# Prompt attention takes its query tiles in the order 0, 7, 1, 6, 2, 5, 3, 4

## The edit

The units take the query tiles in the order 0, 7, 1, 6, 2, 5, 3, 4, both groups of a tile one after the other as before. Buffers and semaphore counts that went by the tile's number now go by its turn, `u // 2`. The slots of `mx` for the far and edge maxima (1 and 2 of 3) are set to a very small number when the looks of a unit begin, from unit 2 on, since a short unit doesn't write those that the long one before it filled.

```diff
-    units = [(i, g) for i in range(NTI) for g in range(2)]
+    turn_of = (0, 7, 1, 6, 2, 5, 3, 4)
+    units = [(i, g) for i in turn_of for g in range(2)]
...
                 if c == 0:
-                    e.wait_ge(s_ql, i + 1)
+                    e.wait_ge(s_ql, u // 2 + 1)
...
                     for h in range(8):
-                        mm = e.matmul(o[:, 16 * h:16 * h + 16], QA[:, i % 2, h, :].bitcast(F32), kcd[:, h // 4, :], start=True, stop=True)
+                        mm = e.matmul(o[:, 16 * h:16 * h + 16], QA[:, u // 2 % 2, h, :].bitcast(F32), kcd[:, h // 4, :], start=True, stop=True)
...
-                e.matmul(o, kh[:, z, g, P * j:P * j + P], QA[:, i % 2, 4 * g:4 * g + 4, :].rearrange("p h n -> p (h n)"), start=True, stop=False)
+                e.matmul(o, kh[:, z, g, P * j:P * j + P], QA[:, u // 2 % 2, 4 * g:4 * g + 4, :].rearrange("p h n -> p (h n)"), start=True, stop=False)
...
-            def queries_low(i):
-                e.wait_ge(s_qh, 2 * i + 2)
+            def queries_low(n):
+                i = turn_of[n]
+                e.wait_ge(s_qh, 2 * n + 2)
...
                 b = u % 2
+                if c == 0 and u >= 2:
+                    e.memset(mx[:, b, :, :, 1:3], 3 * NEG)
+                    e.drain()
...
-                    if i >= 2:
-                        e.wait_ge(s_fin, 2 * i - 2)
-                    e.tensor_copy(cT[:, i % 2, :], o[:, 0:P]).then_inc(s_seen, 1)
+                    if u >= 4:
+                        e.wait_ge(s_fin, u - 2)
+                    e.tensor_copy(cT[:, u // 2 % 2, :], o[:, 0:P]).then_inc(s_seen, 1)
...
-                    if k == min(2, n - 1) and g == 0 and i + 1 < NTI:
-                        queries_low(i + 1)
+                    if k == min(2, n - 1) and g == 0 and u // 2 + 1 < NTI:
+                        queries_low(u // 2 + 1)
...
-            def queries_high(i, pp):
-                if i >= 2:
-                    e.wait_ge(s_sc, gbase[2 * i - 2])
+            def queries_high(n, pp):
+                i = turn_of[n]
+                if n >= 2:
+                    e.wait_ge(s_sc, gbase[2 * n - 2])
...
-                    if k == 0 and g == 1 and i + 1 < NTI:
-                        cmp_exps(i + 1)
-                    if g == 0 and i + 1 < NTI and k < 2:
-                        queries_high(i + 1, 64 * k)
+                    if k == 0 and g == 1 and u // 2 + 1 < NTI:
+                        cmp_exps(u // 2 + 1)
+                    if g == 0 and u // 2 + 1 < NTI and k < 2:
+                        queries_high(u // 2 + 1, 64 * k)
```

More of the change, by code:

```diff
@@ L2065, in look @@
                     for h in range(8):
-                        mm = e.matmul(o[:, 16 * h:16 * h + 16], QA[:, i % 2, h, :].bitcast(F32), kcd[:, h // 4, :], start=True, stop=True)
+                        mm = e.matmul(o[:, 16 * h:16 * h + 16], QA[:, u // 2 % 2, h, :].bitcast(F32), kcd[:, h // 4, :], start=True, stop=True)
                 elif form == "cmpT":
-                    e.wait_ge(s_cp, i + 1)
+                    e.wait_ge(s_cp, u // 2 + 1)
                     mm = e.transpose(o[:, 0:P], sc[:, :, :].rearrange("p h j -> p (h j)"), ident)
@@ L2071, in look @@
                     for a in range(4):
-                        mm = e.matmul(o[:, P * a:P * a + P], QA[:, i % 2, 4 * g + a, :], kh[:, 1, g, P * (i - 4):P * (i - 3)], start=True, stop=True)
+                        mm = e.matmul(o[:, P * a:P * a + P], QA[:, u // 2 % 2, 4 * g + a, :], kh[:, 1, g, P * (i - 4):P * (i - 3)], start=True, stop=True)
                 else:
@@ L2075, in look @@
                     for kind, j, n in pieces:
-                        mm = e.matmul(o[:, at:at + P * n], QA[:, i % 2, 4 * g + a, :], kh[:, KINDS.index(kind), g, P * j:P * j + P * n],
+                        mm = e.matmul(o[:, at:at + P * n], QA[:, u // 2 % 2, 4 * g + a, :], kh[:, KINDS.index(kind), g, P * j:P * j + P * n],
                                       start=True, stop=True)
@@ L2135, in final @@
                         e.matmul(o, O[:, z, 2 * b:2 * b + 2, :].rearrange("p a d -> p (a d)"), ident, start=z == 0, stop=False)
-                    mm = e.matmul(o, vbd[:, P * (2 * g + b):P * (2 * g + b) + P], cT[:, i % 2, :], start=False, stop=True)
+                    mm = e.matmul(o, vbd[:, P * (2 * g + b):P * (2 * g + b) + P], cT[:, u // 2 % 2, :], start=False, stop=True)
                 mm.then_inc(s_fin, 1)
@@ L2163, in _ @@
         def _(e):
-            def queries_low(i):
-                e.wait_ge(s_qh, 2 * i + 2)
+            def queries_low(n):
+                i = turn_of[n]
+                e.wait_ge(s_qh, 2 * n + 2)
                 for pp in (0, 64):
-                    src, at = qT[pp:pp + 64, :, P * i:P * i + P], QA[pp:pp + 64, i % 2, pp // 64::2, :]
-                    mm = e.tensor_tensor(QA[64 - pp:128 - pp, i % 2, pp // 64::2, :], src, at.bitcast(F32), ALU.subtract)
+                    src, at = qT[pp:pp + 64, :, P * i:P * i + P], QA[pp:pp + 64, n % 2, pp // 64::2, :]
+                    mm = e.tensor_tensor(QA[64 - pp:128 - pp, n % 2, pp // 64::2, :], src, at.bitcast(F32), ALU.subtract)
                 mm.then_inc(s_ql, 1)
@@ L2210, in compressed @@
                 i = units[u][0]
-                e.wait_ge(s_ce, i + 1)
+                e.wait_ge(s_ce, u // 2 + 1)
                 e.tensor_reduce(cs[:, :], sc[:, :, :], AX.X, ALU.add)
@@ L2284, in _ @@
         def _(e):
-            def queries_high(i, pp):
-                if i >= 2:
-                    e.wait_ge(s_sc, gbase[2 * i - 2])
-                e.activation(QA[pp:pp + 64, i % 2, pp // 64::2, :], qT[pp:pp + 64, :, P * i:P * i + P], ACT.Copy).then_inc(s_qh, 1)
+            def queries_high(n, pp):
+                i = turn_of[n]
+                if n >= 2:
+                    e.wait_ge(s_sc, gbase[2 * n - 2])
+                e.activation(QA[pp:pp + 64, n % 2, pp // 64::2, :], qT[pp:pp + 64, :, P * i:P * i + P], ACT.Copy).then_inc(s_qh, 1)
             def queries_again(u, pp):
@@ L2326, in evacuate, with cmp_exps @@
                 e.activation(OT[:, z, :], K.ps[0:65, 2 + z, :], ACT.Copy).then_inc(s_evac, 1)
-            def cmp_exps(i):
-                e.wait_ge(s_ca, i + 1)
+            def cmp_exps(n):
+                e.wait_ge(s_ca, n + 1)
                 e.activation(sc[:, :, :], sc[:, :, :], ACT.Exp).then_inc(s_ce, 1)
```

## The computation

```python
Q_BLOCK, WINDOW, N_SEL, CMP_BLOCK = 128, 512, 16, 64

def nsa_query_block(q, qpos, gates, kc, vc, ksb, vsb, kw, vw, kwpos, rel_bias):
    ...
    lc = jnp.einsum('btgnd,bjgd->bgntj', qg, kc).astype(jnp.float32) * scale + bias_c
    pc = masked_softmax(lc, dist_c >= 0)
    o_cmp = jnp.einsum('bgntj,bjgd->btgnd', pc, vc)
    ...
    ls = jnp.einsum('btgnd,bgtsd->bgnts', qg, ks).astype(jnp.float32) * scale + bias_s
    ps = masked_softmax(ls, valid[:, :, None])
    o_slc = jnp.einsum('bgnts,bgtsd->btgnd', ps, vs)
    ...
    mask_w = (dist_w >= 0) & (dist_w < WINDOW) & (kwpos >= 0)[None, :]
    lw = jnp.einsum('btgnd,bsgd->bgnts', qg, kw).astype(jnp.float32) * scale + bias_w
    pw = masked_softmax(lw, mask_w)
    o_win = jnp.einsum('bgnts,bsgd->btgnd', pw, vw)
    o = gt[:, :, 0] * o_cmp + gt[:, :, 1] * o_slc + gt[:, :, 2] * o_win
```

## The kernel as it stood

| | |
|---|---|
| median of 3 runs | 3649.1 us (3646.59 to 3651.74) |
| profiled execution, time | 3645.02 us |
| profiled execution, span | 3643.2 us |
| PE busy in the span | 2954.7 us (81%) |
| DVE busy | 1165.7 us (32%) |
| ACT busy | 744.8 us (20%) |
| mean granted TensorE clock | 0.873 |
| first and last scores of the prompt attention | 1229.0 and 1556.4 us |

### Profiler output for the unedited kernel

The page is one execution under the profiler, slowest core; times in us unless marked ns, Lnnn a source line. Parts: engine busy times, 40 slices in busy tenths (PEclk is TensorE's granted clock), DMA queues, the critical chain, the costliest instruction groups (busy, mean ns, idle before and its releaser), DMA issues. The chain is left out here.

```text
span 3643.2 us, 49560 instructions
## 1 busy us (share of the span) xinstructions
PE 2954.7 (81%) x21778; PEld 2534.4 (70%) x21778; DVE 1165.7 (32%) x2009; ACT 744.8 (20%) x1106; POOL 139.1 (4%) x182
## 2 busy tenths in 40 slices
PE   4896888666793689969689999845767699999998
PEld 2793788544791455546578888843646599999998
DVE  3235444334104456513211111324222422222222
ACT  2113222101111334411111110112121222222222
POOL 0000222000200000011000000000000000000000
PEclk7895989758895699979899999977878799999999
DMA  3400000104302000044521111211021111111111
GB/s 115 153 24 10 3 3 3 15 0 133 49 24 86 1 1 1 1 166 150 211 58 40 39 44 30 94 59 35 1 81 35 41 47 42 46 47 47 47 47 60
DMA packets 175573, 190.27 MB, mean 52 GB/s; under 512 B 17468, under 2 KB 157951, under 8 KB 170126
## 3 DMA queue, kind: packets, MB, share of 16 engines
q1 hardware_dynamic: 165425, 126.05, 11.5%
q0 software_dynamic: 8848, 60.69, 4.7%
q10 hardware_dynamic: 1086, 0.37, 0.0%
HBM read 164.47 MB, written 26.95 MB: 53 GB/s over the span
## 5 line engine op out<-in xcount | busy, mean ns | idle before, releaser
L426 PE MATMUL ps<-xf_h,ff_high 128*128 128x352 f32 x768 | 248.7, 324 | 23.9 <-DVE ff_low L415 23.9
L2998 PE MATMUL ps<-ff_hidden_high,ff_high 128*128 128x352 f32 x768 | 249.2, 324 | 4.8 <-issue 4.8
L3000 PE MATMUL ps<-ff_hidden_high,ff_low 128*128 128x352 f32 x768 | 249.0, 324 | 0.0
L2999 PE MATMUL ps<-ff_hidden_low,ff_high 128*128 128x352 f32 x768 | 249.0, 324 | 0.0
L427 PE MATMUL ps<-xf_l,ff_high 128*128 128x352 f32 x768 | 247.2, 322 | 0.0
L428 PE MATMUL ps<-xf_h,ff_low 128*128 128x352 f32 x768 | 247.1, 322 | 0.0
L426 PE MATMUL ps<-xn_h,pj_high 128*128 128x352 f32 x528 | 174.6, 331 | 48.1 <-DVE pj_low L415 48.1
L426 PE MATMUL ps<-xn_h,me_high 128*128 128x352 f32 x576 | 192.7, 335 | 9.0 <-DVE me_low L415 9.0
L427 PE MATMUL ps<-xn_l,me_high 128*128 128x352 f32 x576 | 185.3, 322 | 0.0
L428 PE MATMUL ps<-xn_h,me_low 128*128 128x352 f32 x576 | 185.1, 321 | 0.0
L427 PE MATMUL ps<-xn_l,pj_high 128*128 128x352 f32 x528 | 173.1, 328 | 0.0
(11 more groups left out here) (646 smaller groups left out, 6169.5 us busy)
## 6 DMA issues: line engine op xcount, KB each, us to landing
ff_raw<-in_w_ff SPq DMA_DIRECT2D x64, 512.0 KB, 4.1
me_raw<-in_w_in SPq DMA_DIRECT2D x24, 512.0 KB
pj_raw<-in_w_in SPq DMA_DIRECT2D x21, 512.0 KB, 4.3
xn_high<-xn_h POOLq DMA_DIRECT2D x1, 4224.0 KB, 14.7
xn_low<-xn_l POOLq DMA_DIRECT2D x1, 4224.0 KB, 24.4
xn_h<-xn_high POOLq DMA_DIRECT2D x1, 4224.0 KB, 13.7
xn_l<-xn_low POOLq DMA_DIRECT2D x1, 4224.0 KB, 23.2
xn_h<-xn_high SPq DMA_DIRECT2D x1, 4224.0 KB, 13.2
```

Of the source, the lines that this page charges most:

```text
L426: e.matmul(o, W.hi[:, z, k, :], rh[:, k, n], start=k == ks[0], stop=False)
L2998: e.matmul(o, W.hi[:, u % NSPL, 2 * k + z, :], hh[:, r, ns], start=k == 0, stop=False)
L2999: e.matmul(o, W.hi[:, u % NSPL, 2 * k + z, :], hl[:, r, ns], start=False, stop=False)
L3000: mm = e.matmul(o, W.lo[:, u % NSPL, 2 * k + z, :], hh[:, r, ns], start=False, stop=k == GB - 1)
```

## A guess before measuring

TensorE was taken to limit long units, and looks that can't be hidden to delay short ones. +16.5 us exposed, some 6 and 4 given back, −3 for the clock, plus memsets: net about +3, 3652 us, range 3641 to 3664.

## On the chip

New time over old: 1.0051, so slower.

| | before | after |
|---|---|---|
| median | 3646.82 us (3644.29 to 3651.74, 6 runs) | 3666.53 us (3661.82 to 3669.71, 6 runs) |
| ratio to before | | 1.0051, 95% interval 1.0038 to 1.0064 |
| span of the profiled execution | 3643.2 us | 3660.8 us |
| prompt attention, first scores to last output copy | 336.7 us | 352.8 us |
| of that, TensorE busy | 297.7 us | 311.1 us |

What follows compares the result with a forecast made beforehand.

Steps and rivals of the forecast that it cites:

- the clock term: Prompt attention: the clock rises sooner behind short tiles, but falls again in tiles 1 and 2; counted as −3 us.
- The exposed looks: Short units of tiles 0, 1, 2 can't hide the further looks of tiles 7, 6, 5: +16.5 us in sum.
- The give-back: Long units of tiles 4 to 6 carry fewer looks: some 6 us of TensorE work and about 4 of gaps off.
- The resets: Memsets of the maxima slots in the prompt attention: fourteen times about 0.1 us.
- The sum: Exposed looks, give-back, clock and memsets of the prompt attention taken together: net about +3 us.
- the strongest way to a faster kernel: Short tiles at full clock between long ones save 10 us or more, exposed looks cost half: about 3640 us.

## Review

### Why the prediction was wrong

Some words first. A unit is one query tile with one group of heads; tiles 0 to 3 make short units, tiles 4 to 7 long ones. The looks of a unit are score products that TensorE makes, while the unit ahead of it runs, so that VectorE can take the maxima from them. The stage is the prompt attention.

The main cause of the 19.7 us between the medians: the short units of group 1 of tiles 0, 1 and 2 now have to carry the 14 looks of tiles 7, 6 and 5 instead of 5, 9 and 9. TensorE thins out while VectorE reduces them, and it is granted its half clock for 69.5 us of the stage instead of 43.1. With 19 looks of tiles 7, 6 and 5 left out in both orders, the changed order cost 6.4 us instead of 19.7. With three unneeded matmuls behind every look in the units of tiles 1 and 2 these ran at full clock and got shorter, 22.5 us instead of 26.7 and 25.3 instead of 27.4, and the kernel 8 us faster. With more such filling in all short units the stage of the changed order was 1.4 us longer than that of the natural one filled in the same way, instead of 16.1 us unfilled.

The prediction said 3652 us, in a range of 3641 to 3664, and the time was 3666.5. It held slower likelier than faster (0.33 against 0.22), which came true, but gave most to a change within 0.2% (0.45), and the range ended below the measured time. It forecast +3 us on a median of three runs, 3649.1 us; measured over six runs on either side it is +19.7 us on 3646.8.

**The step that failed is the clock term, in sign and size.** The prediction counted -3 us: a dense tile follows a short one at once, so the clock rises sooner, and falls again in tiles 1 and 2. The granted clock shows 26.4 us more at half speed in the stage, and the units that carry the looks have more than all of it: 26.1 us instead of 13.1 in tile 0, 13.7 instead of 10.2 in tile 1, 10.2 instead of none in tile 2, 6.8 instead of 3.4 in tile 3.

What a us at half clock costs can be estimated from pairs of kernels. The changed order was 16.1 us longer in the stage than the natural one with 26.4 us more of half clock. With short units filled in both orders it was 1.4 us longer with 11.9 us less. A straight line through these gives (16.1 - 1.4) / (26.4 + 11.9) = 0.38 us for each, so some 10 of the 16.1 us are the clock and some 6 the rest. The natural kernel of the first pair has no resets; with the order 0, 1, 2, 3, 7, 6, 5, 4 in its place, which has them, the changed order is 10.2 us longer with 13.6 us more of half clock, and the line gives 0.35 and some 9 us. This is an estimate, as the filled kernels also have other work and each stage was traced once. The pair without the 19 looks fits it: 9.8 us more of half clock, 2.9 us longer, where 0.38 times 9.8 is 3.7.

The Trainium skill, "TensorE: Matmul & The Clock Gate", section "Terms", puts the penalty at about the throttled time times the share of the clock withheld, here one half. By that rule 26.4 us would cost an estimated 13.2; the pairs above give 9 to 10. That part of the half clock fell where TensorE was waiting for VectorE anyway would explain the difference, but no run shows it apart. Its section "HAM oscillation — how this bites in real kernels" tells of a loop whose waits let the clock fall again and again, there for a DMA. Here the trace shows the like with VectorE as the one waited for: in the unit of tile 1 the clock went from 1.00 to 0.50 while VectorE was busy for 3.6 of 4 us.

**The exposed looks: right in kind, priced too high by themselves.** The prediction held that a short unit can't hide the looks of a long tile, and priced the further looks at 8.5, 5.5 and 2.5 us for tiles 0, 1 and 2. The units got longer by 9.6, 4.5 and 7.3. The first two look well met, but these lengths hold the clock's cost too, while the price for tile 0 was VectorE's own work on nine looks, at its full length (VectorE's busy time in the three units rose by 6.8, 4.5 and 2.6 us). With the short units filled the same further looks cost 3.5, 3.5 and 2.3 us, tile 1 at full clock in both orders, tile 0 with 6.8 us less of half clock in the changed one. Tile 2 was exceeded most: it had no half clock before and got 10.2 us of it. Kept at full clock by the filling it was 25.3 us long, 2.1 less, with 43 matmuls added.

**Tile 3 was left out.** It carries 13 looks of tile 4 and one for the block means as before, and was taken as unchanged. It took 2.1 us more, with 99 matmuls on both sides, at a granted clock of 0.88 instead of 0.93.

**The give-back was right in size, not shown in its parts.** The prediction took 10 us off the long units that carry fewer looks now, 6 of work and 4 of gaps. The units of group 1 of tiles 4 to 7 got shorter by 1.9, 1.9, 4.0 and 1.4 us, 9.2 together. They have 4.1 us less of half clock between them, so by 0.38 us each some 1.6 us of this are the clock.

**The resets were put too low.** Resets of the slots that a short unit leaves unwritten were counted at about 1.4 us. Their busy time is 1.0 us (72 ns each), but VectorE's next instruction comes 0.15 or 0.19 us after a reset starts, which makes 2.3 us in all. In the order 0, 1, 2, 3, 7, 6, 5, 4, with all of them in place, the kernel took 3648.8 us, a ratio of 1.0010 (0.9999 to 1.0020). In its trace the first seven units, whose work and order are those before the change, took 3.3 us more than before; 1.8 of these lie in tile 0, with 5.2 us more at half clock. So the resets are a small part of the loss, but more than nothing.

**The sum was rounded towards no change.** The terms as written, 16.5 - 6 - 4 - 3 + 1.4, give +4.9 and not +3. With the clock at +9 to +10 in place of -3 they give some 17 to 18, and the stages are 16.1 us apart, the spans 17.6. That closeness is partly luck, as the looks and the give-back were both priced high and the resets low.

**What the prediction named as the strongest way to a faster kernel**, short tiles at full clock between long ones, came true in part and was worth nothing: the first unit of tile 1 had no half clock any more where it had 1.5 us, and took 13.55 us instead of 13.50.

What stays open: how the 9.6 us of tile 0 divide. Its unit starts at half clock in both orders, and no run had it at full clock throughout. With the short units filled it was 3.5 us longer in the changed order, but with 3.4 us at half clock against 10.2. And with the same five looks it was 19.9 us long in the one trace before the change and 21.7 in three later kernels, with 13.1 and 18.3 us at half clock; whether the resets or chance did this isn't shown.

### What to carry to other kernels

In a software pipeline where one unit does the preparation of the next, what mattered here was not how long and short units alternate but who carries whose preparation. So sort such that a short unit is not followed by one with a long preparation, or spread the preparation by its own size. When a change makes TensorE wait in small pieces for another engine, price the granted clock as a term of its own, beside the other engine's work. Compare units from one piece of the same work to the next; a marker that moves within the unit shifts time between neighbours. A unit that repeats unchanged work in several kernels shows how much of a difference is the reset or the chance of one execution.

### What the runs showed of the hardware

More work made a stretch shorter: 42 matmuls added to a unit with 88 took it from 26.7 to 22.5 us, and the granted clock stayed at 1.00 instead of a mean of 0.74. In the unfilled unit the clock fell from 1.00 to 0.50 over two stretches of 4 us in which the profile had TensorE busy for 2.83 and 3.59 us, with 9 and 8 matmuls in them; in the filled unit the like stretches had 27 and 29 matmuls and were busy for 3.54 and 3.99 us, at 1.00. So a stretch can read as well filled (3.59 of 4 us) and run at half speed. More of such filling, in all short units of the natural order, where 43.1 of the stage's 336.7 us had been at half clock, only cost time: the kernel was 18 us slower than without. A reset of 16 columns was busy for 72 ns and held the next VectorE instruction back for 0.15 to 0.19 us.
